# Expert stage of a two-layer diffusion backbone: full-row weight chunks, k outermost, the second product one expert behind the first

**Profiler page.** One profiled execution on the slowest core, in us unless ns is written; L12 is line 12 of the kernel. 1 busy time (PEld: TensorE's weight loads), 2 busy tenths in 40 slices (PEclk: granted clock), 3 DMA queues, 4 the chain that ended last, 5 costly groups with the idle time before them and its releaser, 6 DMA issues.

```text
span 1357.2 us, 17981 instructions
## 1 busy us (share of the span) xinstructions
PE 1247.8 (92%) x6884; PEld 1064.3 (78%) x6884; DVE 921.8 (68%) x1065; ACT 602.7 (44%) x725; POOL 45.3 (3%) x88
## 2 busy tenths in 40 slices
PE   4778979798999999999997998989999999999995
PEld 2556737675788885888875876879999999999995
DVE  3679848777666643344536766557989889889784
ACT  3431226723322221222124357456666667666661
POOL 0000100000101010000000000000000000000000
PEclk9898989899999999999998999969999999999997
DMA  8554520052556561443421320739999999999980
GB/s 353 180 168 146 192 81 1 1 184 65 189 185 219 181 217 62 140 139 139 173 91 62 125 94 1 217 90 323 332 309 346 301 314 335 309 310 337 310 285 33
DMA packets 247184, 255.74 MB, mean 188 GB/s; under 512 B 6686, under 2 KB 232150, under 8 KB 245974
## 3 DMA queue, kind: packets, MB, share of 16 engines
q1 hardware_dynamic: 234272, 212.89, 48.9%
q0 software_dynamic: 11520, 41.95, 8.8%
q10 hardware_dynamic: 1334, 0.13, 0.1%
HBM read 253.90 MB, written 1.05 MB: 188 GB/s over the span
## 4 chain that ended last, share of the span: by engine, by line
PE 71%; DVE 15%; ACT 5%; DMA 5%; issue 3%; ACTq 0%; SPq 0%; DVEq 0%
PE ps L286 19%; PE ps L287 19%; PE ps L288 19%; DMA ada<-in_w_ada_dram 3%; PE ps L1088 2%; DVE wl L259 2%; DVE acc_mix L367 2%; PE ps L686 2%; PE ps L658 2%; DVE mwl L1079 2%; DVE rstd L616 2%; PE ps L393 2%; DMA raw<-in_w_in_dram 2%; ACT mwh L1072 1%; DVE tmp L535 1%
## 5 line engine op out<-in xcount | busy, mean ns | idle before, releaser
L1079 DVE TENSOR_TENSOR mwl<-mraw,mwh 128x2816 fp32r<-128x2816 f32 x96 | 295.4, 3089 | 44.2 <-ACT mwh L1072 44.1
L286 PE MATMUL ps<-xh,wh 128*128 128x512 f32 (+1 forms) x768 | 291.1, 379 | 36.6 <-DVE wl L259 20.1
L287 PE MATMUL ps<-xl,wh 128*128 128x512 f32 (+1 forms) x768 | 283.7, 369 | 0.0
L288 PE MATMUL ps<-xh,wl 128*128 128x512 f32 (+1 forms) x768 | 283.5, 369 | 0.0
L1072 ACT ACTIVATE mwh<-mraw 128x2816 fp32r<-128x2816 f32 x96 | 244.4, 2554 | 17.7 <-PE ps L288 17.7
L259 DVE TENSOR_TENSOR wl<-raw,wh 128x2048 fp32r<-128x2048 f32 x59 | 135.1, 2291 | 146.0 <-ACT wh L253 145.9
L286 PEld LDWEIGHTS ps<-xh,wh 128*128 128x128 f32 x768 | 149.2, 194 | 70.3 <-issue 33.0
L286 PE MATMUL ps<-mwh,xg_h 128*128 128x352 f32 x512 | 167.3, 327 | 2.5 <-DVE xg_l L1196 2.5
L287 PEld LDWEIGHTS ps<-xl,wh 128*128 128x128 f32 x768 | 149.4, 195 | 23.7 <-issue 1.2
L288 PEld LDWEIGHTS ps<-xh,wl 128*128 128x128 f32 x768 | 148.8, 194 | 23.8
L288 PE MATMUL ps<-mwh,xg_l 128*128 128x352 f32 x512 | 165.2, 323 | 0.0
(11 more groups left out here) (206 smaller groups left out, 1724.4 us busy)
## 6 DMA issues: line engine op xcount, KB each, us to landing
mraw<-in_moe_w_dram SPq DMA_DIRECT2D x128, 704.0 KB, 6.2
ada<-in_w_ada_dram POOLq DMA_DIRECT2D x80, 512.0 KB, 4.6
raw<-in_ffn_w_dram SPq DMA_DIRECT2D x33, 1024.0 KB, 5.1
mraw<-in_moe_w_dram SPq DMA_DIRECT2D x32, 768.0 KB, 5.8
mraw<-in_moe_w_dram SPq DMA_DIRECT2D x32, 640.0 KB, 7.4
raw<-in_w_in_dram SPq DMA_DIRECT2D x18, 1024.0 KB, 5.1
raw<-in_w_out_dram SPq DMA_DIRECT2D x8, 1024.0 KB, 5.7
ada_a<-in_w_ada_dram SPq DMA_DIRECT2D x4, 1024.0 KB, 8.1
```

Source lines behind the costliest of these rows:

```text
L286: pe.matmul(out_ap, lh, rh, start=first, stop=False)
L287: pe.matmul(out_ap, lh, rl, start=False, stop=False)
L288: return pe.matmul(out_ap, ll, rh, start=False, stop=last)
L1079: dve.tensor_tensor(mwl[:, m_slot(j), :], mraw[:, m_slot(j), :], mwh[:, s, :], ALU.subtract).then_inc(sem("mlo"), 1)
```

**Timings so far.**

| what | before |
|---|---|
| time, median of 3 runs (lowest to highest) | 1360.12 us (1360.07 to 1361.29) |
| the profiled execution: its time, its span | 1358.94 us, 1357.2 us |
| from the first product of expert 0 (907.1 us) to the end of the span | 450.1 us |
| 955 to 1285 us in stretches of 55 us: PE busy / granted clock | 54.4 us / 1.00 |
| the same stretches: DVE busy, ACT busy, DMA rate | 46.3 to 47.0 us, 35.8 to 36.6 us, 317 to 321 GB/s |
| 1285 to 1340 us: PE busy / granted clock | 52.29 us / 0.97 |
| 1340 to 1357.2 us: PE busy / granted clock | 3.04 us / 0.62 |
| waits of PE's matmuls on DVE in 930 to 1357 us | 4.2 us (mwl, 7 times), 2.7 us (ht_l, once), 2.4 us (ye_l, once) |
| one gather (32 matmuls, L1088); its copy xg_h; its rest xg_l | 3.52 us; 1.02 us; 1.23 us |
| split of one chunk: ACT (mwh), DVE (mwl) | 2.55 us, 3.09 us |
| put back of one expert, 8 matmuls of 512 columns | 1.85 us |

**Reference program.**

```python
D_MODEL, SEQ, N_EXPERTS, D_FF_EXPERT = 1024, 256, 8, 1408

def swiglu(x, w1, w3, w2):
    return (jax.nn.silu(x @ w1) * (x @ w3)) @ w2

def moe_swiglu(x, router, w1, w3, w2):
    logits = (x @ router).astype(jnp.float32)
    top_v, top_i = lax.top_k(logits, 2)
    gates = jax.nn.softmax(top_v, axis=-1)
    combine = jnp.sum(jax.nn.one_hot(top_i, N_EXPERTS) * gates[..., None], axis=-2)
    out = jnp.zeros_like(x)
    for e in range(N_EXPERTS):
        out = out + combine[..., e:e + 1] * swiglu(x, w1[e], w3[e], w2[e])
    return out
...
h = h + g2 * moe_swiglu(xn2, ...)      # g2: the adaLN gate; the output of the program
```

**Change tried.** A chunk of w1 and w3 is now one k tile of 128 rows with all 2 x 1408 columns; a chunk of w2 is 3 tiles of 128 rows (the last one 2) with all 1024 columns. So the first product runs over k outermost and fills six PSUM banks at once (pieces of 512, 512 and 384 columns for each of w1 and w3); SiLU and the multiplication come for a whole expert at its last k chunk. The second product fills two banks, and that of expert e-1 runs behind the first product of expert e; the loop handles two experts per turn. The transposition of e-1 and the put back of e-2 stand between the k chunks of e. The gather of e+1 runs after the first chunk of the second product; for expert 0, which has no second product behind it, right after its first product. In the first pass g2 and the residual are applied to the sum before the last expert is put back, the last expert's rows are multiplied by g2 on their own, in two halves, and the output is stored in four quarters. The chunk count (12 per expert, the last w2 chunk shorter), the ring of 6, the three slots of the high part and the bytes read are as before.

```diff
-            if j < 8:
-                dst = mraw[:, s, :].rearrange("p (k w n) -> p k w n", k=KT, w=2)
-                for w, src in enumerate((moe_w1, moe_w3)):
-                    sp.dma_start(dst[:, :, w, :], src.rearrange("a e (k p) n -> p (a e k) n", p=P)[
-                        :, bass.ts(e, KT), j * MC:(j + 1) * MC]).then_inc(sem(f"mraw{s}"), 16)
+            for w, src in enumerate((moe_w1, moe_w3)):
+                sp.dma_start(mraw[:, s, w * F_EXP:(w + 1) * F_EXP], src.rearrange("a e (k p) n -> p (a e k) n", p=P)[
+                    :, bass.ds(e * KT + k, 1), :].rearrange("p k n -> p (k n)")).then_inc(sem(f"mraw{s}"), 16)
...
+        def up_chunk(pe, q, e, kind, k):
+            c = chunk(kind, k)
+            pe.wait_ge(sem("mlo"), gemms(q, e, c))
+            w = mwh[:, c % 3, :], mwl[:, m_slot(c), :]
+            x = xg_h[:, k, :], xg_l[:, k, :]
+            for a, n in PIECES:
+                for part in range(2):
+                    o = part * F_EXP + a
+                    last = product(pe, x, (w[0][:, o:o + n], w[1][:, o:o + n]), ps[:, a // 512 + NP * part, 0:n],
+                                   k == 0, k == KT - 1)
+                    if k == KT - 1 and (a + n < F_EXP or part == 0):
+                        last.then_inc(sem("up"), 1)
+            last.then_inc(sem("mgemm"), 1)
+
+        def down_chunk(pe, q, e, c, d, ht, bank, by_half=False):
+            pe.wait_ge(sem("mlo"), gemms(q, e, c))
...
+            for f, half in steps:
+                o = (f - d * DOWN_T) * D + half * 512
+                last = product(pe, (ht[0][:, f * P:(f + 1) * P], ht[1][:, f * P:(f + 1) * P]),
+                               (w[0][:, o:o + 512], w[1][:, o:o + 512]), ps[:, bank + half, :], f == 0, f == FT - 1)
...
+        def m_pe(pe, q, e, kind, pair):
             g = e + EXPERTS * q
+            for k in range(KT):
+                if k == 0:
+                    if kind or q:
+                        pe.wait_ge(sem("hg"), NP * g)
+                    pe.wait_ge(sem("xg_l"), g + 1)
+                up_chunk(pe, q, e, kind, k)
+                if kind >= 1 and k == 1:
+                    if kind >= 2:
+                        pe.wait_ge(sem("ye_l"), yes(q, e - 2))
+                    hidden_t(pe, 6, 0, 8)
+                if kind >= 1 and k == 3:
+                    pe.wait_ge(sem("ht_l"), hts(q, e - 1) + 1)
+                    hidden_t(pe, 6, 8, FT)
+                    if kind >= 2:
+                        pe.wait_ge(sem("spot"), g - 1)
+                        place_t(pe, 7, 0, spot)
+                if kind >= 2 and k in (4, 5):
+                    b = k - 4
+                    if b == 0:
+                        pe.wait_ge(sem("ht_l"), hts(q, e - 1) + 2)
+                        pe.wait_ge(sem("place"), g - 1)
+                    else:
+                        pe.wait_ge(sem("yacc"), 4 * (g - 2) + 6)
+                    for half in range(2):
+                        put_half(pe, b, half, 6 + half, place)
+            if kind == 0:
+                pe.wait_ge(sem("hg"), NP * g + NP)
+                gather(pe, q, 1)
+                return
+            for d in range(MCH - KT):
+                if d == 0:
+                    pe.wait_ge(sem("ht_l"), hts(q, e - 1) + 2)
+                    if kind >= 2:
+                        pe.wait_ge(sem("yacc"), 4 * (g - 2) + 8)
+                down_chunk(pe, q, e, chunk(kind, KT + d), d, (ht_h, ht_l), 6)
+                if d == 0 and kind < EXPERTS - 1:
+                    pe.wait_ge(sem("hg"), NP * g + NP)
+                    gather(pe, q, e + 1)
+                if d == 1 and kind == EXPERTS - 1:
+                    pe.wait_ge(sem("hg"), NP * g + NP)
+                    hidden_t(pe, 0, 0, FT)
...
+            if q == 0:
+                dve.wait_ge(sem("htok"), 2)
+                for b in range(2):
+                    dve.wait_ge(sem("yacc"), 4 * g + 4)
+                    dve.tensor_tensor(ytok[:, b, :], ytok[:, b, :], g2b[:, :], ALU.mult).then_inc(sem("gated"), 1)
+                for b in range(2):
+                    dve.wait_ge(sem("gated"), b + 1)
+                    dve.tensor_tensor(ytok[:, b, :], ytok[:, b, :], htok[:, b, :], ALU.add).then_inc(
+                        sem("based"), 1)
...
+            for half in range(2):
+                for b in range(2):
+                    sum_dve(dve, q, last, 2 * half + b, b, half, (2, 6)[half] + b, before=4 * g + 4)
...
-            for b in range(2):
-                sp.wait_ge(sem("result"), b + 1)
-                sp.dma_start(out[0].rearrange("(b p) d -> b p d", p=P)[b], ytok[:, b, :]).then_inc(sem("stored"), 16)
+            for half in range(2):
+                for b in range(2):
+                    sp.wait_ge(sem("yacc"), 4 * EXPERTS + 2 * half + b + 1)
+                    c = slice(half * 512, (half + 1) * 512)
+                    sp.dma_start(out[0].rearrange("(b p) d -> b p d", p=P)[b][:, c], ytok[:, b, c]).then_inc(
+                        sem("stored"), 16)
```

More of the change, by code:

```diff
@@ L37 @@
 FT = F_EXP // P
-MC = F_EXP // 8
-MSLOT = 2 * MC * KT
-MCH = 8 + D // CW
+DOWN_T = 3
+MSLOT = DOWN_T * D
+MCH = KT + -(-FT // DOWN_T)
 MRING = 6
-assert MSLOT == FT * CW
+PIECES = [(a, min(512, F_EXP - a)) for a in range(0, F_EXP, 512)]
+NP = len(PIECES)
+assert MSLOT >= 2 * F_EXP and MCH % MRING == 0 and EXPERTS % 2 == 0
 GROUPS = 6
@@ L1027, in gates_dve, with iterations @@
             link(last)
[L1029 to L1045, removed]
+        def iterations(eng, body, final):
+            body(0, 0, 0)
+            body(1, 1, 0)
+            with eng.Fori(0, (EXPERTS - 4) // 2) as i:
+                body(2 + 2 * i, 2, 1 + i)
+                body(3 + 2 * i, 3, 1 + i)
+            body(EXPERTS - 2, EXPERTS - 2, EXPERTS // 2 - 1)
+            body(EXPERTS - 1, EXPERTS - 1, EXPERTS // 2 - 1)
+            final()
@@ L1046, in m_load, with chunk, m_slot, gemms @@
+        def chunk(kind, j):
+            return j if kind == 0 else j - (MCH - KT)
+        def m_slot(c):
+            return (c + MRING // 2) % MRING
+        def gemms(q, e, c):
+            return MCH * EXPERTS * q + MCH * e + c + 1
+        def up_load(sp, q, e, kind, k):
+            c = chunk(kind, k)
+            s = m_slot(c)
+            if q or kind or k >= MRING:
+                sp.wait_ge(sem("mgemm"), gemms(q, e, c) - MRING)
+            elif k == 0:
                 sp.wait_ge(sem("ycl1"), CT)
@@ L1047, in m_load @@
                 sp.wait_ge(sem("yal1"), 2 * CT)
[L1048 removed]
+            elif k == MRING // 2:
                 sp.wait_ge(sem("gemm_done"), CHUNKS)
[L1050 to L1060 removed]
@@ new lines, in down_tiles, with down_load @@
+        def down_tiles(d):
+            return range(d * DOWN_T, min((d + 1) * DOWN_T, FT))
+        def down_load(sp, q, e, c, d):
+            s = m_slot(c)
+            sp.wait_ge(sem("mgemm"), gemms(q, e, c) - MRING)
+            src = moe_w2.rearrange("a e (k p) n -> p (a e k) n", p=P)
+            f0, f1 = down_tiles(d)[0], down_tiles(d)[-1] + 1
+            for a, b in ((f0, f1 - 1), (f1 - 1, f1)):
+                sp.dma_start(mraw[:, s, (a - f0) * D:(b - f0) * D].rearrange("p (k n) -> p k n", k=b - a),
+                             src[:, bass.ds((e - 1) * FT + a, b - a), :]).then_inc(sem(f"mraw{s}"), 16)
@@ new lines, in m_cols, with m_arrived, m_hi @@
+        def m_cols(kind, j):
+            if kind and KT <= j < MCH:
+                return D * len(down_tiles(j - KT))
+            if kind == EXPERTS - 1 and j >= MCH:
+                return D * len(down_tiles(j - MCH))
+            return 2 * F_EXP
+        def m_arrived(eng, q, e, c):
+            eng.wait_ge(sem(f"mraw{m_slot(c)}"),
+                        32 * ((MCH * EXPERTS // MRING) * q + (MCH // MRING) * e + c // MRING + 1))
+        def m_hi(act, q, e, kind, j):
+            c = chunk(kind, j)
+            n = m_cols(kind, j)
+            m_arrived(act, q, e, c)
+            if q or kind or c >= 3:
+                act.wait_ge(sem("mgemm"), gemms(q, e, c) - 3)
+            act.activation(mwh[:, c % 3, 0:n], mraw[:, m_slot(c), 0:n], ACT.Copy).then_inc(sem("mhi"), 1)
@@ new lines, in down_chunk @@
+        def down_chunk(pe, q, e, c, d, ht, bank, by_half=False):
+            pe.wait_ge(sem("mlo"), gemms(q, e, c))
+            w = mwh[:, c % 3, :], mwl[:, m_slot(c), :]
+            steps = [(f, half) for f in down_tiles(d) for half in range(2)]
+            if by_half:
+                steps.sort(key=lambda x: x[1])
+            for f, half in steps:
+                o = (f - d * DOWN_T) * D + half * 512
+                last = product(pe, (ht[0][:, f * P:(f + 1) * P], ht[1][:, f * P:(f + 1) * P]),
+                               (w[0][:, o:o + 512], w[1][:, o:o + 512]), ps[:, bank + half, :], f == 0, f == FT - 1)
+                if by_half and half == 0 and f == FT - 1:
+                    last.then_inc(sem("half"), 1)
+            last.then_inc(sem("mgemm"), 1)
@@ new lines, in hidden_t, with place_t @@
```

(211 more changed lines are left out.)

194 lines of the change are left out of this document (63 added, 131 removed).

**After the run.** Faster: a run takes 0.69% less time than it did.

The changed kernel took 1351.33 us (median of 4, 1348.52 to 1354.20) beside 1360.68 us before: ratio 0.9931, 95% interval 0.9906 to 0.9957, some 9 us shorter where 19 were forecast. On another occasion the same kernel gave 1352.03 beside 1360.48 us, ratio 0.9939 (0.9922 to 0.9957).

The account below looks back on a forecast made before the run. TensorE was taken to bound the expert stage. Fewer matmuls -10.5, last hole -7, end -9, gap behind expert 0 +5 and VectorE interleaving +2 made about 19 us less: 1341 us, 8 times in 10 between 1331 and 1354.

Parts of the forecast that it names:

- the end behind the last product: Behind the last matmul: 16.8 us shrink to about 8, gate and residual done earlier and halves overlapping: 9 us gained.
- the gap behind expert 0: After expert 0's first product, nothing runs behind it: SiLU, gather (3.5 us) and copies (2.25 us) cost about 5 us.
- the hole of the last expert: Between the last expert's two products, 1314.82 to 1322.41 us: 7.6 us, filled by expert 6's second product, about 7 gained.
- The gain by fewer matmuls: Both products of each expert, same columns in fewer matmuls: 1.3 us less per expert, 10 to 11 us in all.
- a constant of 13 ns per matmul: Expert matmuls on TensorE: some 13 ns each beside a cost per column, giving 0.172 us estimated at 384 columns.
- The 2 us of extra waits on VectorE: Expert stage: deeper interleaving on VectorE, near 46 of 52 us busy, may cost TensorE 2 us more.
- the delay of 3.5 us in every expert by VectorE's queue: Rival, every expert: VectorE's in-order queue comes late for TensorE, 3.5 us each, 28 us, time 1367 us; slower 0.10.

**Why the prediction was wrong.**

The forecast was 1341 us, 19 us faster; measured were about 9. The main cause of the outcome: the end behind the last product became 7.4 us shorter in the traces (16.9 to 9.5 us), mostly by taking off it the gate, the residual and the branch around the skipped second pass that stands ahead of them. With gate and residual put back behind the last sums, and the output stored in two pieces again, the kernel took 1355.40 us beside 1352.03 for the changed kernel as it was, and its end 14.6 us beside 9.8. The expert stage gained some 12 us by its longer matmuls, the waits that went with the new order and its filled hole, and lost as much, nearly all of it in one place, behind expert 0: 433.2 us before, 433.4 after (432.2 in a second trace). So the traces hold 7 to 8 of the 9 us; the rest isn't assigned, as the start of the stage alone varies by 4.8 us between traces of this study.

The step that failed is the price of the gap behind expert 0. Expert 0 has no second product to run behind its first one, so TensorE waits there for the SiLU products, gathers for expert 1, and waits again for the copies of what it gathered. The forecast put this at about 5 us, and nothing for the clock. (Gather and copies, 3.5 and 2.25 us, are more than that by themselves; as idle time alone the 5 us can be read.) TensorE was idle for 6.3 us, close to that; but behind the first 3.85 us of idleness the granted clock was 0.50, the gather took 7.1 us instead of 3.6 and the first two chunks of expert 1 took 9.3 instead of 7.6. Together 11.5 us. With unused products put into the two gaps, and every wait as it was, the clock stayed at 1.00 and the changed kernel took 1347.44 us instead of 1352.03; with the gather moved ahead into the first product of expert 0 it took 1348.46. That VectorE, still splitting a chunk of expert 1, makes the first wait so long is read from the trace; no run took it away.

The second miss is the hole of the last expert, between its first and its second product, put at 7.6 us with 7 to be gained. That was read from the chain of waits, between a matmul at 1314.82 and one at 1322.41 us. TensorE worked on until 1319.69 us, off the chain; the waits listed for the kernel before already had it as 2.7 us. It stood still for these 2.7 us and then lost about 1.5 at half clock (that second product took 17.9 us from first to last matmul where a steady one takes 16.5 without its wait), and the changed kernel still has 1.6 us of such gaps in its last expert: 2.6 us gained.

The gain by fewer matmuls, 1.3 us per expert, came out at 1.37 for a steady expert (one in the middle of the row), partly by luck: the second product gave 0.9 us by its matmuls and 0.6 by a wait for VectorE that had been read but not counted, the first product 0.1 instead of 0.5, and what stands between them took 0.2 more. That more matmuls cost time was shown by cutting the products: with 202 more per expert a steady expert took 56.5 instead of 52.7 us. That is 3.8 us where a constant of 13 ns per matmul gives 2.7, so the constant alone doesn't describe it. At full clock a matmul of 512 columns takes 227 ns here, start to start, in the kernel before as in the changed one. The Trainium skill, page "TensorE: Matmul & The Clock Gate", section "Back-to-back issue gap", gives an isolated spacing of columns / 2.4 + 2.5 ns, by which 512 columns would take an estimated 216 ns, and about 131 ns in a sustained stream. The trace agrees with neither, and the measurement decides.

The end was put at 9 us and gave 7.4: the gate, moved ahead, holds VectorE until 1342.5 us, about when the last matmul of the second product ends, and the last put back (the matmuls that bring the last expert's rows to their tokens) then waits 1.6 us for VectorE. With the gate behind it again, the last put back began at once. The 2 us of extra waits on VectorE that the forecast added didn't come, nor did the delay of 3.5 us in every expert by VectorE's queue that it held to be the strongest objection: the waits for the split of a chunk fell from 4.2 us to 0.5 in the whole stage.

The sum of the stage, by the traces: steady experts 7 x 1.37 = 9.6 us less, the last hole 2.6 less, the step behind expert 0 11.5 more, and the first product of expert 0 1.1 more (33.7 instead of 32.6 us, at a granted clock of 0.50 for its first 5.9 us instead of 3.4): 0.4 us more, against 0.2 measured. In the second trace that product took 32.2 us, so the last term is no fixed cost of the change.

**What to carry to other kernels.**

When the order of work is changed, look for the one place where the software pipeline is not yet full: a gap on TensorE there can cost nearly twice its length (6.3 us of idleness cost 11.5 us here), since what followed ran at half clock. Unused products in the gap kept the clock up; work moved out of the gap made it shorter, but the clock still fell behind the 5.5 us that were left. A stretch on the chain of waits that has left an engine is no proof that this engine is idle; read the engine's own timeline before pricing a hole. What follows the last product is bare time: whatever doesn't depend on it, branches included, belongs ahead of it, as long as it doesn't hold up the engine that the last steps need.

**What the runs showed of the hardware.**

- At a pause of 3.85 us without matmuls the granted clock fell to 0.50, in one trace by the end of the pause, in another some 1 us into the gather that followed (mean 0.58 over its 6.23 us). In both it was still there when the gather of 32 matmuls had ended; filled with products, the same stretch kept 1.00.
- A matmul of 128 columns behind one of 256 cost more than its columns: the pair took 0.23 us, one matmul of 384 columns 0.178.
- With the gate behind the last sums, VectorE spent 2.8 us before it without an instruction of its own, where the program only branches around a pass that is skipped.
- The first SiLU of the expert stage was preceded by a table load of 1.28 us (942.20 to 943.48 us). It didn't lengthen the gap behind it by itself: its SiLU was ready at 944.09 us, and VectorE, which needed it next, was busy until 945.37. The Trainium skill, page "ScalarE: Activation LUTs", section "What ACT_TABLE_LOAD costs", gives about 1283 ns; the trace agrees.
